# ScalarE issues the convolution's shifted copies in place of SyncE, and the modulation pieces are dealt out anew

## What was changed

ScalarE, in the odd slots of an A window, after the bias and the square of a convolved chunk, now waits for the gated chunk and issues the 16 copies, which SyncE did before. SyncE keeps the modulation pieces, and in A windows it may go for pieces whose slot comes free later in the same slot of work. The pieces are dealt out anew: windows 1 to 3 have 16, 26, 28 (28, 28, 28 before), windows 4 to 9 have 32, 18, 24, 16, 32, 0 (30, 14, 22, 10, 32, 0), windows 10 to 12 have 28, 28, 8 (24, 24, 0), windows 13 to 15 have 40, 36, 20 (16, 24, 8), windows 16 to 18 have none (26, 26, 12).

```diff
-MODS = [32, 28, 28, 28, 30, 14, 22, 10, 32, 0, 24, 24, 0, 16, 24, 8, 26, 26, 12, 0, 0, 0, 0]
+MODS = [32, 16, 26, 28, 32, 18, 24, 16, 32, 0, 28, 28, 8, 40, 36, 20, 0, 0, 0, 0, 0, 0, 0]
...
                             e.activation(out=cut(tap[0], n), in_=bank(("pw1", k, u, 1), n), func=AF.Tanh,
                                          bias=hb1[:, layer // 3, u:u + 1], scale=0.5
                                          ).then_inc(*act.tick(("th", k, u)))
+                        if at % 2 == 1 and at // 2 < KC:
+                            u = at // 2
+                            b = u % 2
+                            c0 = y_lo((st, s)) - SUBS[s][0]
+                            n = ny((st, s)) + 28
+                            e.wait_ge(*dve.at(("glu", k, u)))
+                            if u >= 2:
+                                e.wait_ge(*pe.at(("conv", k, u - 2)))
+                            elif s > 0:
+                                e.wait_ge(*pe.at(("conv", k - 1, KC - 2 + u)))
+                            elif st > 0:
+                                e.wait_ge(*pe.at(("y", (2, 2), KC - 1)))
+                            for r in range(4):
+                                for j in range(4):
+                                    e.dma_start(out=shifted[32 * r:32 * r + 32, b, j, c0:c0 + n],
+                                                in_=glbf[32 * j:32 * j + 32, b, c0 + r:c0 + r + n]
+                                                ).then_inc(*ev[f"shifted_in{b}"].tick((k, u), 16))
...
-                    pieces(LINE[(k, at)])
-                    if kind == "A" and at % 2 == 1 and at // 2 < KC:
...
-                        for r in range(4):
-                            for j in range(4):
-                                e.dma_start(out=shifted[32 * r:32 * r + 32, b, j, c0:c0 + n],
-                                            in_=glbf[32 * j:32 * j + 32, b, c0 + r:c0 + r + n]
-                                            ).then_inc(*ev[f"shifted_in{b}"].tick((k, u), 16))
+                    pieces(LINE[(k, at)] + (0.9 if kind == "A" else 0.0))
```

## What the kernel has to compute

```python
for i in range(DEPTH):                       # 4 layers
    mod = c_act @ mod_w[i] + mod_b[i]        # (BATCH, 6 * 1024), c_act = silu(c)
    sh_m, sc_m, gt_m, sh_f, sc_f, gt_f = split(mod, 6)
    h = rmsnorm(x, norm_pre_mix[i]) * (1 + sc_m) + sh_m
    kind = i % 3                             # 0: convolution, 1: pooling, 2: short gated conv
    y = mixer[kind](h)
    x = x + gt_m * rmsnorm(y, norm_post_mix[i])
    h = rmsnorm(x, norm_pre_ffn[i]) * (1 + sc_f) + sh_f
    y = conv_ffn(h, ...)                     # causal dwconv w3 between up projection and gate
    x = x + gt_f * rmsnorm(y, norm_post_ffn[i])

def conformer_conv_module(h, ...):           # layers 0 and 3
    a, gt = split(h @ w1 + b1, 2)
    u = a * sigmoid(gt)                      # "glu"
    u = causal_dwconv(u, dw_w) + dw_b        # width 31
    return silu(layernorm(u, ln_g, ln_b)) @ w2 + b2
```

## Baseline

| | |
|---|---|
| median of 3 runs | 3644.7 us (3633.78 to 3834.32) |
| the profiled execution's own time | 3631.15 us |
| its span, slowest core | 3629.6 us (cores 3609.6 to 3629.6 us) |
| busy: PE, DVE, ACT, POOL | 80%, 62%, 46%, 42% |
| mean granted TensorE clock | 0.914 to 0.923 of full |
| chain that ended last, by engine | PE 38%, DVE 19%, issue 16%, SPq 10%, ACT 7%, DMA 6% |

### Profiler output for the unedited kernel

One profiled execution on the slowest core, in us unless ns is written; L12 is line 12 of the kernel. 1 busy time (PEld: TensorE's weight loads), 2 busy tenths in 40 slices (PEclk: granted clock), 3 DMA queues, 4 the chain that ended last, 5 costly groups with the idle time before them and its releaser, 6 DMA issues.

```text
span 3629.6 us, 59042 instructions; the slowest of 8 cores (3609.6 to 3629.6 us)
## 1 busy us (share of the span) xinstructions
PE 2890.9 (80%) x19982; PEld 1784.4 (49%) x19982; DVE 2234.5 (62%) x3136; ACT 1673.4 (46%) x2024; POOL 1524.9 (42%) x1648
## 2 busy tenths in 40 slices
PE   3676759889888788888887889898966676899987
PEld 1343435556455454555554456455543343565654
DVE  4544467578778667666456673847555455649392
ACT  2333456355554645554234464544433344645442
POOL 0222325455564645644221254444421323565554
PEclk9677889999999999999998999999988887999998
DMA  9866757667665556665776577676676765666775
GB/s 249 177 137 132 154 106 131 122 109 123 119 111 97 91 93 125 122 92 87 133 147 106 88 129 118 123 122 112 94 161 146 154 133 87 93 107 121 110 127 95
DMA packets 260134, 442.94 MB, mean 122 GB/s; under 512 B 37120, under 2 KB 86912, under 8 KB 259840
## 3 DMA queue, kind: packets, MB, share of 16 engines
q0 software_dynamic: 159840, 284.76, 52.1%
q1 hardware_dynamic: 100000, 154.41, 14.0%
HBM read 679.93 MB, written 8.39 MB: 190 GB/s over the span
## 4 chain that ended last, share of the span: by engine, by line
PE 38%; DVE 19%; issue 16%; SPq 10%; ACT 7%; DMA 6%; POOL 2%; DVEq 1%; ACTq 0%; POOLq 0%
PE ps L537 18%; PE ps L538 18%; SPq L1375 9%; DVE tap_s L1015 6%; DMA w_s<-modw 3%; DVE y_s L1094 2%; DVE w_s L960 2%; PE ps L589 2%; ACT tap_s L836 2%; DVE x_s L1101 2%; DVE sqt_s L1117 2%; POOL gsp_s L1261 1%; DVE gl_s L1040 1%; ACT tap_s L812 1%; ACT h_s L805 1%
## 5 line engine op out<-in xcount | busy, mean ns | idle before, releaser
L537 PE MATMUL ps<-h_s,w_s 128*128 128x356 bf16 (+7 forms) x5952 | 1878.1, 325 | 378.1 <-DVE tap_s L1015 142.4
L538 PE MATMUL ps<-h_s,w_s 128*128 128x357 bf16 (+7 forms) x5952 | 1876.7, 326 | 0.0
L1015 DVE SCALAR_TENSOR_TENSOR tap_s<-ps,fv_s,tap_s 128x711 f32<-128x711 f32 (+4 forms) x1056 | 925.1, 929 | 550.7 <-ACT tap_s L836 550.1
L537 PEld LDWEIGHTS ps<-h_s,w_s 128*128 128x128 bf16 x5952 | 606.1, 102 | 797.7 <-issue 459.3
L538 PEld LDWEIGHTS ps<-h_s,w_s 128*128 128x128 bf16 x5952 | 601.5, 101 | 341.0
L537 PE MATMUL ps<-gsp_s,w_s 128*128 128x355 bf16 (+5 forms) x2304 | 687.8, 310 | 25.0 <-DMA w_s<-wdn 13.2
L836 ACT ACTIVATE tap_s<-ps,fv_s 128x711 f32<-128x711 f32 (+4 forms) x528 | 487.3, 924 | 452.5 <-PE ps L538 241.4
L538 PE MATMUL ps<-gsp_s,w_s 128*128 128x356 bf16 (+5 forms) x2304 | 687.9, 313 | 0.0
L1261 POOL TENSOR_TENSOR gsp_s<-tap_s 128x711 bf16<-128x711 f32 (+4 forms) x264 | 483.4, 1831 | 302.0 <-ACT tap_s L812 268.8
L1236 POOL DMA_DIRECT2D w_s<-wup x528 | 295.0, 560 | 541.5 <-PE ps L538 236.7
L960 DVE SCALAR_TENSOR_TENSOR w_s<-w_s,cb_s 128x512 f32<-128x512 f32 x384 | 296.9, 783 | 317.4 <-DMA w_s<-modw 316.3
(11 more groups left out here) (111 smaller groups left out, 2129.1 us busy)
## 6 DMA issues: line engine op xcount, KB each, us to landing
w_s<-wup POOLq DMA_DIRECT2D x528, 256.0 KB, 4.6
w_s<-modw SPq DMA_DIRECT2D x384, 256.0 KB, 4.4
w_s<-wdn POOLq DMA_DIRECT2D x192, 224.0 KB, 4.6
w_s<-aw POOLq DMA_DIRECT2D x144, 256.0 KB, 5.2
w_s<-wdn POOLq DMA_DIRECT2D x96, 256.0 KB, 4.8
psp_s<-gl_s SPq DMA_DIRECT2D x512, 46.2 KB, 3.4
w_s<-cwin POOLq DMA_DIRECT2D x72, 256.0 KB, 4.8
w_s<-acv POOLq DMA_DIRECT2D x48, 256.0 KB, 4.9
```

The costliest lines, as they stand in the source:

```text
L537: e.matmul(pair[:, 512 - a:512], lhsT=wt, rhs=src[:, 0:a], start=first, stop=last)
L538: return e.matmul(pair[:, 512:512 + n - a], lhsT=wt, rhs=src[:, a:n], start=first, stop=last)
L1015: e.scalar_tensor_tensor(out=t, in0=bank(("up", k, at, half), n + 2)[:, tapno:tapno + n], scalar=w[:, tapno * 44 + ch:tapno * 44 + ch + 1] ...
```

## Measured

Change in run time: +6.2%.

| | before | after |
|---|---|---|
| median of 4 runs | 3639.24 us | 3861.17 us |
| ratio, 95% interval | | 1.0624 [1.0603, 1.0645] |
| span of the slowest core | 3629.6 us | 3860.9 us |
| PE, DVE, ACT, POOL busy | 80%, 62%, 46%, 42% | 76%, 59%, 43%, 40% |

The kernel became 6.2% slower. In some executions of most kernels here the cores of a die have a lower granted clock and the time is longer (3964.32 us is one such run after); ratios go by the other runs, and so does the time of the kernel with the waits only (3641.65 us; its second run, with such a die, took 3854.12 us).

A forecast was written before the change was run, and what follows sets the result against it. The prediction took the order of SyncE's queue as the limit before, and ScalarE as serial engine of A windows after. Its terms, +30 - 20 + 15 + 3 = +28 us, gave 3670 us, range 3590 to 3745 us.

The forecast's parts named there:

- The step that failed first: Mixer windows: ScalarE becomes serial engine, about 137 us a window in the last mixer (30 us more), 140 in the first.
- The base: Last mixer before the change: 380 / 3 = 127 us per window, from which the forecast 137 us was counted.
- The share of 27%: Last mixer before the change: part of the chain of waits that goes through SyncE's issuing of shifted copies.
- The second step: First mixer, windows 1 to 3: windows of about 145 us come to ScalarE's 140, 12 pieces fewer; 20 us less.
- The third step: FFN windows 13 to 15: 48 more pieces of some 0.8 us on VectorE, 38 us in all, counted as 15 us.
- The fourth term: Other windows: the small additions of pieces cost 3 us.
- The faster end: Mixers: issuing overlaps ScalarE's activations and waits, windows fall to 112 and 130 us; about 3570 us; faster by over 2%: 0.10.

## Afterwards

### Why the prediction was wrong

**What it said.** ScalarE would become the serial engine of the convolution mixer's windows, at 130 to 140 us each; 30 us more in the last mixer (windows 16 to 18), 20 us less in the first (windows 1 to 3), 15 us more in FFN windows 13 to 15, 3 us elsewhere: 3670 us, within 3590 to 3745 us, no clear change. Measured: 3861.17 us against 3639.24 us, 6.2% slower.

**The main cause.** ScalarE issues 16 copies for each of 48 chunks at about 0.61 us each, some 10 us a chunk, and does no activation for most of that time (9.30 us in a chunk of window 17). With the old numbers of pieces and only the issuer changed the kernel took 3796.87 us, 4.2% more than before, all of it in the six mixer windows (1007 us against 846 us). With the new numbers of pieces and SyncE issuing it took 3634.09 us, as long as before (ratio 0.9991 [0.9952, 1.0031]). With the new numbers and ScalarE issuing only 8 of the 16 copies it took 3644.42 us. With ScalarE only waiting where it would issue, and SyncE issuing, it took 3641.65 us. So ScalarE's queue held by 16 issues a chunk makes the kernel slow, and not the order of its waits. It accounts for 161 of the 222 us; the other 60 or so are what the pieces cost in windows 13 to 15, which the mixers give back only when SyncE issues.

**The step that failed first: the length of a mixer window with ScalarE as its serial engine.** It was forecast at 137 us in the last mixer and 140 us in the first, and was 158 and 171 us. Naming the engine was right: issuing on ScalarE had 47% of the last mixer's chain. The mis-sized term is what ScalarE waits besides. For the last mixer the sum had 149 us of work, 240 us of issuing and so some 22 us of waits, 411 us. Measured were 157 us of work and 242 us of issuing, only 17 us of it beside the work, and 92 us in which ScalarE did neither, 474 us. The loop runs through ScalarE: its tanh of the next chunk comes behind the issues, VectorE gates from it (it waited 86 us for the tanh, and 20 us with SyncE issuing and the same pieces), TensorE's projection waits until VectorE is done (70 us, and 25 us with SyncE issuing), and only then is the next chunk there. The two mixers together were forecast at +10 us and came to +141 us.

The base was misread as well. The last mixer was taken as the 380 us from 2670 to 3050 us, and took 405 us, from 2649 to 3053 us. With 135 us a window before, the forecast 137 us would have been 6 us more and not 30 us. The share of 27% for SyncE's copies came from a stretch that began 169 us ahead of the mixer; in the mixer itself it is 38.7%.

**The second step: the first mixer would gain from a SyncE freed of copies.** It was forecast 20 us shorter and was 72 us longer. A gain of that size exists, but SyncE's queue doesn't have to be freed of copies for it: with 12 pieces fewer in window 1, 2 fewer in window 2, and SyncE still issuing, the first mixer took 421 us in place of 441. With ScalarE issuing it took 513 us. With half of the copies on each queue it took 413 us, the shortest.

**The third step: the price of pieces in windows 13 to 15.** A piece is a 256 KB block of the modulation's matrix that VectorE multiplies and sums. 48 more of them were sized at 15 us and cost 66 us, 1.4 us a piece, more than the 0.8 us that the prediction took for one product of VectorE. They cost nearly the same, 61 us, with SyncE issuing, so this term hardly depends on the issuer. The 15 us rested on windows of 205 us here beside 180 us later. That was a reading of cut stretches: before the change windows 13 to 15 took 580 us, 193 us each, and windows 19 to 21, which have no pieces, 576 us with the kernel's end. Of the 66 us TensorE's waits are 53 us (62 us before, 114 us after), 27 us of them for weights (17.0 and 44.3 us), and its own busy time 13 us, at a granted clock of 0.94 beside 0.96. The pieces (1.3 per slot in window 13) ask for two things at once. VectorE, in order, does them between the taps that TensorE waits for. And each holds one of the seven slots that weights need until VectorE comes to it: GpSimd's weight loads waited 119.0 us for VectorE's products of pieces in these windows (87.4 us before). With the last 96 pieces' arithmetic cut to 32 of 512 columns the windows still took 623 us, without their loads still 640 us. How the 66 us divide between the two stays open.

**The fourth term: other windows.** The small additions in windows 4 to 12 were put at 3 us and cost 23 us, 15 us of them in the gated conv (windows 10 to 12), where 16 pieces came on top of 48.

**What took back the gain of the last mixer.** Without pieces that mixer should have been the winner: with SyncE issuing it fell from 405 to 339 us. With ScalarE issuing, taking the same 64 pieces out gave only 13 us (487 to 474), as the loads of pieces were no longer what it waited for. So the change paid 66 us in windows 13 to 15 for a relief most of whose value its other half had removed.

**The rivals of the prediction.** The faster end (3570 us) supposed that VectorE, rid of 64 pieces, lets the last mixer's windows fall to 112 us, and that ScalarE's issuing overlaps its own activations. The first came true only with SyncE issuing: 339 us, 113 us a window. The second did not: two copies of 16 overlap in the chunk of window 17, and 17 of 242 us in the whole last mixer. The Trainium skill, "DMA: Bandwidth & Descriptors", section "Issuing engines are not separate DMA queues", says that starting DMAs from several engines saves only the sequencer's time to start them, usually small beside the transfer. For one copy this case agrees: 0.61 us to issue and 3.4 us to land, and it landed in 3.5 us when SyncE issued it. A burst is another matter, because issues of one queue follow one another: 16 held it for 10 us. "Perfetto Trace Analysis", section "DMA Optimizations", also of the Trainium skill, says that balancing over the issuing engines may help where descriptor generation is the bottleneck. Here moving all 768 copies to ScalarE and nothing else cost 4.2%; moving half of them gave mixers 14 us longer than those with SyncE alone at the same numbers of pieces, so no gain showed in either.

### What to carry to other kernels

A DMA issued from ScalarE's queue cost ScalarE the issuing time in its own program order, and 16 of them stood there like one instruction of some 10 us. Before moving a burst, look at what comes behind it on that engine and whether the next turn of the loop starts there; add the loop (issue, then activation, then gate, then product), not busy time and issue time. An engine's idle time isn't all free for it: of 181 us in which ScalarE was idle in the last mixer, the issues could use about half. Cut the stretches that you compare where the windows begin and end. And measure two halves of a change apart: here one half alone was neutral, the other cost 4.2%, and together they cost 6.2%, as the gain of the one depended on the queue that the other had moved.

### What was not expected of the hardware

The cost of issuing on ScalarE has a knee: 0, 8 and 16 copies a chunk gave 339, 361 and 474 us for the last mixer (760, 774 and 986 us for all six windows). One issue is alike on both queues, 0.59 us on SyncE and 0.61 us on ScalarE, for a copy that moves some 46 KB. It doesn't go by bytes: SyncE's issue of a 256 KB piece took 0.33 us (median). The prediction read 1.4 us for that off one stretch of five issues (6.88 us); it had no part in the sum.
